# The merge's first gate tile projected inside the last pair of heads of the forgetting attention

## The chip, the cores and the metric

The kernel runs on one core of one Trainium2 chip. Its time is that of one execution on the device, in microseconds (us); of three runs the median was 3015.84 us. A profile was taken of one further execution.

## The reference, cut to what matters

Two layers follow each other on 1024 tokens of width 1024, all in float32. The first layer is a hybrid. It normalises its input into `u`, projects it into many parts, and runs an SSD (state space) branch and a forgetting attention of 16 heads beside each other. Then it merges the two:

```
proj = u @ w_in                       # z_att, q, k, v, g_raw, ... are columns of proj
o = forgetting_attention(q, k, v, logf)
y_att = o * silu(z_att)
gates = sigmoid(g_raw + gate_bias)
g_ssd, g_att = split(gates, 2)
merged = g_ssd * (y_ssd @ w_proj_ssd) + g_att * (y_att @ w_proj_att)
h = h + rmsnorm(merged @ w_out, norm_post)
```

The second layer (another mixture of attentions and a gated projection) follows and is not touched.

## The kernel before, in words

The kernel goes through phases that follow each other: `lead_phase`, `ssd_phase`, `ssd_out_phase`, `fox_phase` (the forgetting attention), `merge_phase`, `post_phase`, `mixers_phase`, `tail_phase`. Each phase is a block with one instruction list for each engine, and the engines come together between two blocks. Inside a block they wait for each other by semaphores alone, and each list runs in the order in which it is written.

**Products.** Every projection is a product of three float32r terms (high by high, high by low, low by high), lines 79 to 81. A weight tile has 128 columns of a 1024 x 1024 matrix, so one output tile of 128 x 1024 takes two halves of 512 columns, 8 slices `k` of the contraction and 3 terms: 48 matmuls of 128x512.

**Weights.** All weight tiles come in one long order through two buffers (class `Weights`). SyncE (SP) loads a tile into `w_raw` (L126), GpSimd (POOL) splits it into `w_hi` (L135) and `w_lo` (L137), TensorE (PE) waits for that split. POOL may split a tile when the tile two places ahead of it in the order has been given back, which ScalarE (ACT) does with `act.sem_inc(W.used, 1)`. Loads and splits run two tiles ahead of use, over the borders of phases. So the first two tiles of the merge are loaded and split by the code of `fox_phase`.

**The forgetting attention** works on eight pairs of heads. In a pair there are 14 steps `x` (`units`): 5 blocks of keys for the first 512 queries, then 9 blocks for the second 512. In step x PE writes the scores of step x+1 (L1201, L1203, L1208), ACT takes their exponential (`f_exp`, L1350), DVE adds that up (`f_sum`, L1461), and PE multiplies the exponential of step x with the values (L1254). Between scores and values of a step PE works off its share of projections for the next pair, or of the gate `z` of the present one (`share`, `share_of`, `part`). In the last pair only the 16 pieces of `z` are left (`Z0` and `Z1`, 8 slices each). They stand four to a step in steps 5 to 8. ACT copies them out (`empty`, L1340) and takes their Silu in step 9 (L1388). A projection goes to the two banks of PSUM from column 3072 (`FB`), in turn. At the end of a half stands the sum over partitions (`sums`, L1263).

**The merge** has eight output tiles `f`. For f below 6 there are three products, n = 0 (gate of the SSD branch, columns 0 to 1023 of PSUM), n = 1 (gate of the attention, 1024 to 2047) and n = 2 (attention output by `w_proj_att`, 2048 to 3071). The gates of the last two f were projected earlier. Every half of a product adds one to the semaphore `unit`. ACT first takes over what the last pair left in PSUM (L1601, L1602), then fetches the attention's output `yatt` from memory and makes the eight high parts of it (`m_yhi`, L1611), fetching the second four on the way (L1615). DVE makes the low parts (`m_ylo`, L1651). The product n = 2 of f = 0 waits for all of them (`lo_ok`). Only behind those eight copies does ACT's list come to the sigmoids of the gates, L1629, and to the lines that give the weight tiles back:

```
for f in range(KT):
    for n in range(2):
        for h in range(2):
            if f < FULL:
                act.wait_ge(unit, 6 * f + 2 * n + h + 1)
                if h == 1:
                    act.sem_inc(W.used, 1)        # L1623
```

Below, "the merge's tiles 0, 1, 2" are the first three weight tiles of the merge in this order: (f, n) = (0, 0), (0, 1), (0, 2).

Of the kernel before, what the change touches and what calls it, by code (L numbers as in the profile page):

```python
# [15 lines left out]
KT = D // P  # L16
# [8 lines left out]
HALVES = [(META, META + 512), (META + 512, L)]  # L25
# [120 lines left out]
def least(eng, sem, n):  # L146

    if not isinstance(n, int) or n > 0:
        eng.wait_ge(sem, n)
# [872 lines left out]
def fox_phase(nc, K, u_hi, u_lo, fm):  # L1022
# [5 lines left out]
    PAIRS = ATT_H // 2  # L1028
    units = [(0, kb) for kb in range(5)] + [(1, kb) for kb in range(9)]
    NU = len(units)  # L1030
# [15 lines left out]
    G1, Q0, G2, Q1, K0, K1, K2, Z0, Z1, V0, V1, V2, G0 = range(13)  # L1046
# [9 lines left out]
        share.append(rest[:n])  # L1056
        rest = rest[n:]
    assert not rest and len(share) == NU
    share_of = lambda x, more: [it for it in share[x] if more or it[0] in (Z0, Z1)]

    turn_of = lambda u, more: u if more else (G1, G2, Z0, Z1).index(u)
    index = lambda p, u, more=True: p * NP + PRE + turn_of(u, more)
    with ExitStack() as ctx:
        sb = lambda n, sh, dt=F32: ctx.enter_context(nc.sbuf_tensor(n, sh, dt))
        W = K.W
# [27 lines left out]
        place = lambda r, u, more=True: PRE - r + turn_of(u, more)  # L1093
        ahead = lambda p, x: isinstance(p, int) and p == PAIRS - 1 and x >= 5
        score_bank = lambda p, x: MX if ahead(p, x) and x % 2 == 1 else ST
        nc_src = K.s["nc"].rearrange("(g j) l -> g j l", j=2)
        row_src = K.s["ech"].rearrange("(g j) a l -> g j a l", j=2)
        y_dst = K.s["yatt"]
# [49 lines left out]
        def _(pe):  # L1148
            def part(p, r, u, k, more=True):

                a, b = cols[u]
                n = 4 * p + 3 + tile[u] if more else 4 * p + 3
                if isinstance(p, int) and p < 0 and u in lows:
                    n = tile[u]
                w = n % 2 if isinstance(p, int) else (1 + (tile[u] if more else 0)) % 2
                if k == 0:
                    if not (isinstance(p, int) and (p, u) == (-1, Q1)):
                        free_bank(p, u, more)
                    if u in starts:
                        W.wait(pe, 0, 0, n)  # L1160
                last = gemm_k(nc, u_bank(p, r, u, more, b - a), W.hi[:, w], W.lo[:, w],
                              u_hi[:, k, a:b], u_lo[:, k, a:b], k)
                if k == KT - 1:
                    last.then_inc(proj_mm, 1)

            def free_bank(p, u, more=True):

                if more and u - 2 in lows:
                    pe.wait_ge(proj_low, p * 5 + 5 + lows.index(u - 2) + 1)
                else:  # L1170
                    least(pe, proj_act, index(p, u, more) - 1)

            def turn_values(p, r, u, more=True):

# [68 lines left out]
            def values(p, x, more):  # L1243
                h, kb = units[x]
                n, q0 = rows(h, kb), first(h, kb) - 512 * h
                if kb == 0:
                    pe.wait_ge(o_ok, p * 2 + h + 1)
                if x == 0:
                    pe.wait_ge(proj_act, index(p - 1, G0) + 1)
                if x in (4, 13):  # L1250
                    pe.wait_ge(proj_act, index(p, G1 if x == 4 else G2, more) + 1)
                pe.wait_ge(exp_ok, p * NU + x + 2)
                for j in range(2):
                    last = nc.tensor.matmul(ps[64 * j:64 * j + 64, OB + q0:OB + 512], V[0:n, kb, j],  # L1254
                                            pt[0:n, x % 2, j, q0:512], start=(kb == 0), stop=(kb == 4 + 4 * h))
                last.then_inc(pv_ok, 1)
# [9 lines left out]
            def one(p, r, more, after):  # L1266
                for x in range(NU):
                    if x + 1 < NU:
                        scores(p, r, x + 1)
                    elif more:  # L1270
                        scores(p + 1, 1 - r, 0)
                    if x < 2:
                        maxima(p, r, 8 + x)
                    if more and x in AT_STEP:
                        maxima(p + 1, 1 - r, AT_STEP[x])
                    if x == 2:
                        turn_maxima(p, 1)
                    if more and x == 9:
                        turn_maxima(p + 1, 0)
                    if x == 1:  # L1280
                        sums(p - 1, 1)
                    if x == 6:
                        sums(p, 0)
                    if x < 2:
                        turn_values(p, r, (G1, G2)[x], more)
                    for u, k in share_of(x, more):
                        part(p, r, u, k, more)
                    values(p, x, more)
                if more:
                    turn_values(p, r, G0)  # L1290
                else:
                    sums(p, 1)
# [235 lines left out]
def merge_phase(nc, K, u_hi, u_lo, fm):  # L1528


    with ExitStack() as ctx:
# [40 lines left out]

        @block.tensor
        def _(pe):
            for f in range(KT):
                for n in range(3) if f < FULL else [2]:
                    t = 3 * f + n if f < FULL else 3 * FULL + f - FULL
                    W.wait(pe, 0, 0, t)
                    if n < 2:
                        pe.wait_ge(sig_ok, 4 * f + 2 * n + 2)  # L1580
                    else:
                        if f == KT - 1:
                            pe.wait_ge(sig_ok, 4 * FULL + 2)
                        pe.wait_ge(g2_ok, 2 * f + 2 if f < KT - 1 else 2 * f)
                        if f == 0:
                            pe.wait_ge(lo_ok, KT)
                    wl, wh = W.lo[:, t % 2], W.hi[:, t % 2]
                    for h in range(2):
                        if n < 2:
                            act_hi = lambda k: u_hi[:, k, META + 512 * h:META + 512 * (h + 1)]  # L1590
                            act_lo = lambda k: u_lo[:, k, META + 512 * h:META + 512 * (h + 1)]
                        else:
                            act_hi = lambda k: y_hi[:, k, 512 * h:512 * (h + 1)]
                            act_lo = lambda k: y_lo[:, k, 512 * h:512 * (h + 1)]
                        o = (1024 * n if n < 2 else out_bank(f)) + 512 * h
                        gemm(nc, ps[:, o:o + 512], wh, wl, act_hi, act_lo).then_inc(unit, 1)

        @block.scalar
        def _(act):
            act.sem_inc(sig_ok, 4)  # L1600
            nc.scalar.activation(den, ps[:, 2560:3072], ACT.Copy).then_inc(taken, 1)  # L1601
            nc.scalar.activation(num, ps[:, 2048:2560], ACT.Copy).then_inc(taken, 1)  # L1602
            for k in range(4):
                act.dma_start(raw[:, k], K.s["yatt"][k]).then_inc(y_in[k], 16)
            for k in range(2):
                act.dma_start(pssd[:, k], K.s["pssd"][k]).then_inc(p_in[k], 16)
            for k in range(KT):
                act.wait_ge(y_in[k % 4], 16 * (k // 4 + 1))
                if k == KT - 1:
                    act.wait_ge(last_ok, 3)  # L1610
                nc.scalar.activation(y_hi[:, k], raw[:, k % 4], ACT.Copy).then_inc(hi_ok, 1)  # L1611
                if 1 <= k <= 4:
                    act.wait_ge(lo_ok, k)
                    n = 512 if k == 4 else T
                    act.dma_start(raw[:, k - 1, 0:n], K.s["yatt"][k + 3][:, 0:n]).then_inc(y_in[k - 1], 16)  # L1615
            act.wait_ge(b_in, 16)
# [7 lines that stand above are left out]
                        else:  # L1624
                            act.wait_ge(early_in, 16)
                        if f >= 1:
                            act.wait_ge(g1_ok if n == 0 else g2_ok, 2 * f if n == 0 else 2 * f + 2)
                        src = ps[:, 1024 * n + 512 * h:1024 * n + 512 * (h + 1)] if f < FULL else early[:, 2 * (f - FULL) + n, 512 * h:512 * (h + 1)]
                        nc.scalar.activation((sa if n else sg)[:, 512 * h:512 * (h + 1)], src, ACT.Sigmoid, bias=bias[:, KT * n + f:KT * n + f + 1]).then_inc(sig_ok, 1)  # L1629
                if f >= 1:  # L1630
                    store(act, f - 1)
                act.wait_ge(unit, units_to(f + 1))
                act.sem_inc(W.used, 1)
            store(act, KT - 1)
            for f in (KT - 2, KT - 1):
                act.wait_ge(stored[f % 2], 64)
# [1344 lines left out]
```

## Time and profile before

| | |
|---|---|
| median of three runs | 3015.84 us (3015.16 to 3017.47) |
| profiled execution, its own time | 3019.91 us |
| profiled execution, span from first to last instruction | 3018.1 us |
| mean granted TensorE clock, share of full | 0.973 |
| PE busy | 2861.2 us, 95% of the span |
| DVE busy | 1754.9 us, 58% |
| ACT busy | 1075.6 us, 36% |
| POOL busy | 904.8 us, 30% |
| last pair of heads, on PE | about 1519 to 1563 us |
| merge, on PE | from 1564.19 to about 1790 us |

Times inside a profile are us from the start of its span. A line such as L1254 is a line of the kernel's program. "[1.10 <-ACT f_exp L1350]" behind an instruction means that its engine had been idle for 1.10 us, and that the exponential of L1350 ended this. PEld is the load of weights into the array, which runs beside the matmuls. A name with a q, like ACTq, is the instruction queue of that engine: what it does without computing, such as raising a semaphore. PEclk is the TensorE clock that was granted, as a share of full speed.

### The profile page before, as it was taken

What the parts mean: (1) busy time and instruction counts of PE and PEld (TensorE: products, weight loads), DVE (VectorE), ACT (ScalarE), POOL (GpSimd) and SP (SyncE); (2) the same over time, 40 slices, a digit from 0 to 9 for tenths busy, and PEclk for the clock granted to TensorE, in tenths of its full rate; (3) what the DMA queues carried; (4) which work ended last, traced back from release to release, by engine and by line L of the source; (5) the groups of instructions that cost most, each with busy time, mean ns of one, the idle gap of its engine ahead of it and who ended that gap; (6) DMA issues with size and microseconds to landing.
All of it is one profiled execution on the core that took longest, in us unless ns stands there. A gap on an engine that the chain in (4) does not pass through costs nothing. (4 is left out here: it accounts for less than half of the span.)

```text
span 3018.1 us, 39163 instructions
## 1 busy us (share of the span) xinstructions
PE 2861.2 (95%) x15384; PEld 2124.7 (70%) x15384; DVE 1754.9 (58%) x2614; ACT 1075.6 (36%) x1763; POOL 904.8 (30%) x531
## 2 busy tenths in 40 slices
PE   6999999999997999999999989889999999998898
PEld 5879797977786777777768867656666655554677
DVE  5787878783203444444451135757766777776366
ACT  4342525252101332333341013356666544333132
POOL 2233333333662211111113325422221322130355
PEclk7999999999998999999999999989999999999899
DMA  4232424236331111111123234310111101111634
GB/s 160 58 81 70 84 70 85 70 71 222 113 122 53 47 43 50 47 50 50 50 92 106 76 137 157 108 44 28 36 42 51 56 24 55 55 46 67 231 89 112
DMA packets 114358, 242.02 MB, mean 80 GB/s; under 512 B 8832, under 2 KB 52608, under 8 KB 114176
## 3 DMA queue, kind: packets, MB, share of 16 engines
q1 hardware_dynamic: 64720, 179.22, 18.3%
q10 hardware_dynamic: 49456, 60.30, 6.9%
q8 instruction: 123, 2.02, 0.3%
q14 instruction: 59, 0.48, 0.1%
HBM read 195.38 MB, written 44.11 MB: 79 GB/s over the span
## 5 line engine op out<-in xcount | busy, mean ns | idle before, releaser
L135 POOL TENSOR_SCALAR w_hi<-w_raw 128x1024 fp32r<-128x1024 f32 x212 | 246.1, 1161 | 1553.9 <-ACTq L1325 525.3
L79 PE MATMUL psum<-u_hi,w_hi 128*128 128x512 f32 (+2 forms) x1728 | 631.0, 365 | 13.7 <-PEq L46 5.1
L80 PE MATMUL psum<-u_lo,w_hi 128*128 128x512 f32 (+2 forms) x1728 | 615.7, 356 | 0.0
L81 PE MATMUL psum<-u_hi,w_lo 128*128 128x512 f32 (+2 forms) x1728 | 613.6, 355 | 0.0
L137 POOL TENSOR_TENSOR w_lo<-w_raw,w_hi 128x1024 fp32r<-128x1024 f32 x212 | 542.0, 2556 | 17.7
L79 PEld LDWEIGHTS psum<-u_hi,w_hi 128*128 128x128 f32 x1728 | 328.0, 190 | 69.5 <-issue 27.7
L80 PEld LDWEIGHTS psum<-u_lo,w_hi 128*128 128x128 f32 x1728 | 328.1, 190 | 32.8 <-issue 1.9
L81 PEld LDWEIGHTS psum<-u_hi,w_lo 128*128 128x128 f32 x1728 | 327.7, 190 | 33.3
L79 PE MATMUL psum<-h_hi,w_hi 128*128 128x512 f32 x640 | 277.7, 434 | 18.3 <-DVE h_lo L1804 9.8
L81 PE MATMUL psum<-h_hi,w_lo 128*128 128x512 f32 x640 | 254.0, 397 | 0.0
L80 PE MATMUL psum<-h_lo,w_hi 128*128 128x512 f32 x640 | 253.6, 396 | 0.0
L2448 DVE TENSOR_TENSOR a_exp<-psum,a_strips 128x1024 f32<-128x1024 f32 x128 | 156.4, 1222 | 131.8 <-PE psum L2156 130.4
L2308 ACT ACTIVATE a_exp<-a_exp 128x1024 f32<-128x1024 f32 x128 | 135.6, 1059 | 240.0 <-DVE a_exp L2448 239.9
L79 PEld LDWEIGHTS psum<-h_hi,w_hi 128*128 128x128 f32 x640 | 122.1, 191 | 96.0 <-issue 63.1
L1350 ACT ACTIVATE f_exp<-psum 128x1024 f32<-128x1024 f32 (+4 forms) x112 | 82.2, 734 | 192.9 <-PE psum L1208 94.0
L81 PEld LDWEIGHTS psum<-h_hi,w_lo 128*128 128x128 f32 x640 | 122.1, 191 | 28.1
L80 PEld LDWEIGHTS psum<-h_lo,w_hi 128*128 128x128 f32 x640 | 122.5, 191 | 25.7 <-issue 5.1
L1446 DVE CUSTOM_DVE_ANT_0 f_junk<-psum,f_decay,f_max 128x512 f32<-128x512 f32 (+2 forms) x96 | 60.3, 665 | 133.9 <-PE psum L1231 120.6
L79 PE MATMUL psum<-t_hi,w_hi 128*128 128x512 f32 x256 | 110.0, 430 | 16.2 <-DVE t_lo L2788 9.8
L603 ACT ACTIVATE decay<-decay,ssd_small 128x128 f32<-128x128 f32 x256 | 78.4, 388 | 101.3 <-DVE decay L803 97.0
L79 PE MATMUL psum<-yo_hi,w_hi 128*128 128x512 f32 x256 | 100.8, 394 | 6.0 <-DVE yo_lo L1006 3.4
L81 PE MATMUL psum<-t_hi,w_lo 128*128 128x512 f32 x256 | 102.4, 400 | 0.0
(386 smaller groups left out, 5223.4 us busy)
## 6 DMA issues: line engine op xcount, KB each, us to landing
w_raw<-in_w_all SPq DMA_DIRECT2D x212, 512.0 KB, 3.7
sums_rows<-s_acs ACTq DMA_DIRECT2D x32, 512.0 KB, 8.7
a_strips<-in_strips SPq DMA_DIRECT2D x12, 960.0 KB, 6.6
f_decay<-s_nc SPq DMA_DIRECT2D x16, 520.0 KB, 5.6
s_y<-conv_out ACTq DMA_DIRECT2D x16, 512.0 KB, 2.9
yo_raw<-s_y ACTq DMA_DIRECT2D x8, 1024.0 KB, 10.5
x_tok<-in_x SPq DMA_DIRECT2D x8, 512.0 KB, 7.3
s_xT<-xT SPq DMA_DIRECT2D x8, 512.0 KB, 6.0
```

Of the source, the lines that this page charges most:

```text
L79: nc.tensor.matmul(out, w_hi[:, k], a_hi, start=(k == 0 and first), stop=False)
L80: nc.tensor.matmul(out, w_hi[:, k], a_lo, start=False, stop=False)
L81: return nc.tensor.matmul(out, w_lo[:, k], a_hi, start=False, stop=(k == kk - 1 and final))
L135: self.nc.gpsimd.tensor_scalar(self.hi[:, r], self.raw[:, r], 1.0, 1.0, ALU.mult, ALU.mult).then_inc(self.hi_done, 1)
L137: self.nc.gpsimd.tensor_tensor(self.lo[:, r], self.raw[:, r], self.hi[:, r].bitcast(F32), ALU.subtract).then_inc(self.ready, 1)
L603: last = nc.scalar.activation(seg[:, d % 3, r], seg[:, d % 3, r], ACT.Exp, scale=-1.0, bias=sm[:, g, 0, d, r:r + 1])
L1350: nc.scalar.activation(pt[0:n, x % 2, :, q0:512], src[:, :, q0:512], ACT.Exp, scale=0.125).then_inc(exp_ok, 1)
L1446: last = nc.vector.tensor_tensor_reduce(out=junk[:, j, o:o + e - a], in0=ps[:, MX + 512 * j + o:MX + 512 * j + o + e - a], in1=ncb[:, j, a ...
L2308: nc.scalar.activation(pt[:, X % 3], pt[:, X % 3], ACT.Exp, scale=0.125).then_inc(exp_ok, 1)
L2448: tt(pt[:, X % 3], ps[:, score_bank(X):score_bank(X) + 1024].rearrange("p (j c) -> p j c", j=2), strip, ALU.add).then_inc(add_ok, 1)
```

## The change

The 16 pieces of `z` of the last pair move from steps 5 to 8 into steps 2 to 5, four to a step. The first gate tile of the merge, (f, n) = (0, 0), is projected in the last pair, in 16 pieces of three matmuls, two pieces to a step in steps 6 to 13, between scores and values. It goes to the two banks from column 3072 and stays there until the merge. The merge's PE list no longer has that product; it raises `unit` by the product's two counts at its start. ACT reads the first sigmoid from column 3072. No other list is changed.

```
-    share_of = lambda x, more: [it for it in share[x] if more or it[0] in (Z0, Z1)]
+    share_of = lambda x, more: share[x] if more else parts([Z0, Z1])[4 * (x - 2):4 * (x - 2) + 4] if x >= 2 else []
...
+        gate_bank = lambda h: ps[:, FB + 512 * h:FB + 512 * h + 512]
+        gate_parts = [(h, k) for h in range(2) for k in range(KT)]
+        GATE_AT = {x: gate_parts[2 * (x - 6):2 * (x - 6) + 2] for x in range(6, NU)}
...
+            def merge_gate(p, h, k):
+
+                a, b = HALVES[h]
+                if k == 0:
+                    if h == 0:
+                        W.wait(pe, 0, 0, 4 * PAIRS)
+                    pe.wait_ge(proj_act, index(p, Z1, False) + 1)
+                gemm_k(nc, gate_bank(h), W.hi[:, 0], W.lo[:, 0], u_hi[:, k, a:b], u_lo[:, k, a:b], k)
...
                     for u, k in share_of(x, more):
                         part(p, r, u, k, more)
+                    if not more:
+                        for h, k in GATE_AT.get(x, []):
+                            merge_gate(p, h, k)
                     values(p, x, more)
...
         @block.tensor
         def _(pe):
+            pe.sem_inc(unit, 2)
             for f in range(KT):
-                for n in range(3) if f < FULL else [2]:
+                for n in (range(3) if f else (1, 2)) if f < FULL else [2]:
...
-                        src = ps[:, 1024 * n + 512 * h:1024 * n + 512 * (h + 1)] if f < FULL else early[:, 2 * (f - FULL) + n, 512 * h:512 * (h + 1)]
+                        o = 3072 if (f, n) == (0, 0) else 1024 * n
+                        src = ps[:, o + 512 * h:o + 512 * (h + 1)] if f < FULL else early[:, 2 * (f - FULL) + n, 512 * h:512 * (h + 1)]
```

## Rows read from the trace of the kernel before

**Rows 1.** Busy time by engine in stretches of the last pair and the merge's start.

```profile
core 0: us, PE busy (x) PEld busy (x) DVE busy (x) ACT busy (x) POOL busy (x), PEclk, DMA share, GB/s
1519.00:1532.50 13.50, 12.40 (x123) 6.98 (x121) 10.33 (x18) 6.29 (x15) 3.31 (x2) 1.00 0.05 20
1532.50:1554.00 21.50, 21.50 (x108) 12.61 (x108) 10.70 (x11) 7.28 (x9) 0.48 (x1) 1.00 0.04 13
1564.10:1586.70 22.60, 22.47 (x96) 17.95 (x96) 16.64 (x12) 12.69 (x14) 4.21 (x2) 1.00 0.69 268
```

**Rows 2.** What PE waited for, 1510 to 1600 us (in total, times, longest).

```profile
PE psum L1254 <- ACT f_exp L1350: 3.0, 2, 1.9
```

**Rows 3.** The same view, 1590 to 1790 us.

```profile
PE psum L79 <- DVE m_pssd L1666: 2.0, 1, 2.0
```

**Rows 4.** PE in order of time, last pair: start, duration, line, shape, idle before.

```profile
1532.40 0.29 PE L1254 MATMUL psum<-f_exp,f_v 16*64 16x16 f32 x4 [1.10 <-ACT f_exp L1350]
...
1550.05 0.25 PE L1208 MATMUL psum<-maskq,halfid 64*128 64x48 bf16 x4
1550.23 0.50 PE L79 MATMUL psum<-u_hi,w_hi 128*128 128x512 f32 x1
...
1553.22 1.08 PE L1254 MATMUL psum<-f_exp,f_v 128*64 128x512 f32 x4
...
1555.06 0.26 PE L1208 MATMUL psum<-maskq,halfid 64*128 64x64 bf16 x4
1555.25 1.08 PE L1254 MATMUL psum<-f_exp,f_v 128*64 128x512 f32 x4
...
1560.56 0.68 PE L1254 MATMUL psum<-f_exp,f_v 128*64 128x272 f32 x4 [1.91 <-ACT f_exp L1350]
...
1562.17 1.08 PE L1263 MATMUL psum<-f_sum,ones 128*64 128x512 f32 x4
```

**Rows 5.** ACT in order of time, steps 9 to 11 of the last pair.

```profile
1556.22 1.28 ACT L1388 ACT_TABLE_LOAD   x1
...
1559.88 0.93 ACT L1350 ACTIVATE f_exp<-psum 128x544 f32<-128x544 f32 x2
```

**Rows 6.** PE in order of time: first gate matmul, last before tile 2, tile 2's first.

```profile
1564.19 0.47 PE L79 MATMUL psum<-u_hi,w_hi 128*128 128x512 f32 x1 [0.95 <-ACTq L1600]
...
1586.27 0.39 PE L81 MATMUL psum<-u_hi,w_lo 128*128 128x512 f32 x1
1587.47 0.50 PE L79 MATMUL psum<-m_yhi,w_hi 128*128 128x512 f32 x1 [0.81 <-POOL w_lo L137]
```

**Rows 7.** POOL in order of time: splits of the merge's tiles 0 and 2.

```profile
1520.01 2.39 POOL L137 TENSOR_TENSOR w_lo<-w_raw,w_hi 128x1024 fp32r<-128x1024 f32 x1
...
1582.41 1.69 POOL L135 TENSOR_SCALAR w_hi<-w_raw 128x1024 fp32r<-128x1024 f32 x1 [25.38 <-ACTq L1623]
1584.18 3.24 POOL L137 TENSOR_TENSOR w_lo<-w_raw,w_hi 128x1024 fp32r<-128x1024 f32 x1
```

**Rows 8.** Line L1623, 1560 to 1600 us: its count, duration, first and last start.

```profile
L1623 ACTq EVENT_SEMAPHORE  x2: 17/17/17, 1582.2 to 1586.7; - x2
```

**Rows 9.** ACT and DVE in order of time, start of the merge.

```profile
1564.09 0.60 ACT L1601 ACTIVATE fox_last<-psum 128x512 f32<-128x512 f32 x1 [2.32 <-PEq L1063]
...
1582.09 1.06 ACT L1611 ACTIVATE m_yhi<-m_raw 128x1024 fp32r<-128x1024 f32 x1 [0.16 <-DMA m_raw<-s_yatt]
...
1579.42 5.75 DVE L1651 TENSOR_TENSOR m_ylo<-m_raw,m_yhi 128x1024 fp32r<-128x1024 f32 x4 [1.89 <-ACT m_yhi L1611]
```

**Rows 10.** PE in order of time, behind two long idle times of later phases.

```profile
1799.76 0.77 PE L79 MATMUL psum<-h_hi,w_hi 128*128 128x512 f32 x1 [9.75 <-DVE h_lo L1804]
1800.32 0.63 PE L80 MATMUL psum<-h_lo,w_hi 128*128 128x512 f32 x1
...
1805.32 0.44 PE L79 MATMUL psum<-h_hi,w_hi 128*128 128x512 f32 x1
...
2840.60 0.80 PE L79 MATMUL psum<-t_hi,w_hi 128*128 128x512 f32 x1 [6.41 <-POOL w_lo L137]
...
2846.86 0.40 PE L79 MATMUL psum<-t_hi,w_hi 128*128 128x512 f32 x1
```

**Rows 11.** Busy time and granted clock around the first of them.

```profile
1795.00:1800.00 5.00, 0.24 (x1) 0.27 (x2) 1.03 (x2) 1.26 (x2) 0.00 (x0) 0.52 0.71 213
1800.00:1805.00 5.00, 5.00 (x12) 3.48 (x13) 3.51 (x6) 3.33 (x6) 0.00 (x0) 0.50 0.98 345
1805.00:1810.00 5.00, 5.00 (x23) 4.08 (x22) 0.83 (x2) 1.74 (x2) 0.00 (x0) 0.96 1.03 396
```

## The prediction

> **What bounds the kernel now.** I read the busy time of the stretches around the border of the two phases first, then what PE waited for, then each engine in order of time. In the stretches the reader is to see that PE has next to nothing free where the change puts work: 12.40 of 13.5 us busy, then 21.50 of 21.5 us, and 22.47 of 22.6 us in the two gate products [rows 1]. The table of waits says the same from the other side: in the whole of the last pair PE stood still twice, 3.0 us together, each time for an exponential of ACT [rows 2]. In order of time these are 1.10 us ahead of the values of step 4 and 1.91 us ahead of those of step 11 [rows 4]. The second is the price of ACT's Silu: from 1556.22 to 1559.88 us ACT loads a table, computes, and loads a table again, and the exponential of step 11 stands behind that [rows 5]. So the last pair has about 3 us of holes on PE, and the moved product is much more than that.
>
> The second thing to read is what starts the merge's tile 2, the product that follows the two gate tiles. PE runs from 1564.19 to 1586.27 us (start of the last matmul), and starts tile 2 at 1587.47 us, released by POOL's split of its weights [rows 6]. That split began at 1582.41 us after 25.38 us of idleness and was released by ACT's line L1623 [rows 7], whose first execution is at 1582.2 us [rows 8]. The semaphore `unit` already stood at two when the first gate tile was through, at about 1564.19 + 48 x 0.232 = 1575.3 us. L1623 came 6.9 us later, since it stands in ACT's list behind the eight copies `m_yhi`, the last of which starts at 1582.09 us [rows 9]. Tile 2 is thus held by a chain that begins with the merge and that PE's gate products merely lie beside: entry, fetch of `yatt`, eight copies on ACT, L1623, split on POOL.
>
> **The change part by part.** The pace: 96 matmuls, 95 intervals between 1564.19 and 1586.27 us, so 0.2324 us each, 11.16 us for a tile [rows 6]. A group of 12 matmuls put between scores and values costs more than 12 such intervals: from 1550.23 to 1553.22 us, 2.99 us, 0.20 us above 2.79 [rows 4]. Without a group, scores and values follow by 0.19 us (1555.06 to 1555.25), with one the group follows by 0.18 us, so 2.99 us is what a group adds. A group of 6, as the gate has it, is then 2.99 - 6 x 0.2324 = 1.60 us.
>
> *z pieces into steps 2 to 5.* Steps 2, 3 and 4 get a group of 12 each, step 5 keeps one: 3 x 2.99 = 8.97 us, less the 1.10 us hole of step 4, which they fill: +7.87.
>
> *Steps 6 to 8.* A group of 6 in the place of one of 12: 3 x (1.60 - 2.99) = -4.17, which leaves +3.70.
>
> *Steps 9 to 13.* Five new groups of 6: +8.00, which makes +11.70. The hole of step 11 closes: the exponential of step 10 moves by 3.70 us with its scores, and the Silu and the exponential of step 11 with it, while PE gets to the values of step 11 about 8.5 us later than it would without its old wait. So -1.91, and PE leaves the last pair **9.8 us later**. The last instruction of the pair, the sum of L1263, starts at 1562.17 us now [rows 4].
>
> The new waits cost nothing. The weights of the gate tile were split by 1520.01 + 2.39 = 1522.4 us [rows 7], before step 1. The wait for Z1 to be copied out stands in step 6 behind the values of step 5, the scores of step 7 and the sum, more than 3 us after Z1's last matmul, and the copy takes 0.60 us. Behind it on PE the whole pair is queued, so it would show at once. DVE and ACT are under half and a third busy in the middle stretch, 10.70 and 7.28 of 21.5 us [rows 1], so steps of about 3.7 us on PE still cover an exponential and a sum. The bounds of this part: below, that PE's rows hide room, taken up as a rival; above, about 2 us if the exponentials come late in the shortened steps 6 to 8. I take 9.8, because each term is a distance between rows.
>
> *The merge loses a product.* From its entry (ACT's first copy at 1564.09 us [rows 9]) the chain to tile 2 runs as before, 23.4 us to 1587.47. Nothing in ACT's, SP's or POOL's list is changed: `unit` is raised earlier, but L1623 isn't reached earlier. So the removed 11.16 us bring **nothing**; they turn into a wait. PE is through with tile 1 at 11.4 us and idle until 23.4 us, **12 us**. If the weights were no obstacle, `m_ylo` would be: its last one ends at 1579.42 + 5.75 = 1585.17 us [rows 9], 2.3 us ahead of the present start.
>
> *The clock behind that wait.* This hole is longer than any that the last pair has now. In the stretch that ends a hole of 9.75 us the granted clock is 0.52 and then 0.50 of full, which is the level of 1.2 GHz, and 0.96 in the stretch after it [rows 11]. The twelve matmuls from 1799.76 to 1805.32 us take 5.56 us instead of 2.79, that is +2.8; the fifteen from 2840.60 to 2846.86, behind 6.41 us of idleness, take 6.26 instead of 3.49, again +2.8 [rows 10]. The trace has no such hole at this place; the bounds are 0 and a whole tile at the low pace (48 x 0.195, 0.195 being the surplus of one interval, 9.4 us), and I take **+2.8 us** from these two, the nearest rows in length.
>
> Nothing later takes it back: in the remaining merge PE waits once, for 2.0 us [rows 3], so it sets the pace there, and everything behind moves along. The read from column 3072 in place of column 0 and the semaphore raised by PE cost nothing that a row shows.
>
> The sum is 9.8 + 0 + 2.8 = **+12.6 us**. The profiled execution would have a span of 3030.7 us and a time of 3032.5 us. That execution is 4.1 us above the median of the runs, so for the median I add the 12.6 to 3015.84: **3028.4 us**.
>
> One rule of the Trainium skill speaks against this reading of PE as full. *Perfetto Trace Analysis*, section "Identifying the Most-Contended Engine", says that the busy share of matmuls is a poor measure of headroom since matmuls are pipelined, and that the share of weight loads is to be used. By it the 21.5 us stretch, with 12.61 us of loads, has room that the gate products with 17.95 of 22.6 do not have. I don't follow it, because scores and values come in pairs of narrow matmuls that lower the loads without freeing the array, and because the groups of 12 in that stretch run at the pace of the gate products.
>
> **The rivals.**
>
> *Hidden room.* The share of loads is 0.59 in the middle stretch and 0.79 in the gate products [rows 1]. If that difference were free time, (1 - 0.587 / 0.794) x 21.5 = 5.6 us of the pieces would vanish: +7.0, 3022.8 us. For it: the ends of matmuls are modelled. Against: the groups go at the full pace of the gate products [rows 4, 6]. 6%.
>
> *The clock doesn't fall*, or falls and comes back within a few matmuls: +9.8, 3025.6 us. Against it stand both holes of rows 10. 8%.
>
> *Tile 2 is let go by the early counts.* If POOL's split came early, tile 2 would start with the last `m_ylo`, 2.3 us earlier: +10.3, 3026.1 us. It needs L1623 to come before the copies, against rows 8. 5%.
>
> *More is lost in the last pair* (exponentials late in steps 6 to 8) or the clock stays low for more matmuls: +14.5, 3030.3 us. For it: 16 exponentials and sums share a shorter time. 9%.
>
> *The last pair swallows the pieces: not slower.* If PE is paced there by the circle of scores, exponential and values, then its rows are spaced by ACT, and the 48 matmuls and their seams ride along. The pair then ends when it does now, and only the clock's 2.8 us are added: 3018.6 us, no measurable change. It decides if the pair grows by less than 3.2 us. For it: 3.0 us of PE's waits there are for exponentials [rows 2]. Against: those 3.0 us are all of them. 5%. The same with tile 2 freed as well gives about 3016 us. That the time falls by over 0.2% needs still more; 2%.
>
> That the change doesn't do what it says I leave at nothing: its pieces are whole instructions in PE's list.
>
> **How the numbers follow.** A measurement of this kernel tells about 0.2%, 6.0 us, from no change. The forecast has 65% (3025.9 to 3030.4 us by itself). Its neighbours at 3022.8, 3025.6, 3026.1 and 3030.3 us are all slower by more than 6.0 us too: 65 + 6 + 8 + 5 + 9 = 93%. No change has 5%, faster 2%. The range 3022.0 to 3031.5 holds these five and leaves out less than 2 in 10.
>
> **What would show it.** In the trace after: the first matmul of the merge about 9.8 us later than 1564.19; no wait of PE at steps 4 and 11; a wait of PE of about 12 us before tile 2, ended by POOL's `w_lo`; L1623 for the first time again 18.1 us after ACT's first copy; and some twelve matmuls of tile 2 at 0.43 us from start to start, with a granted clock of 0.5. A wait before tile 2 below 5 us, or a last pair grown by less than 5 us, would prove the forecast wrong; so would a wait that ends at once with `m_ylo`.

## The result, and the profile after

The changed kernel takes **3028.61 us** (median of seven runs, 3027.66 to 3028.85), the kernel before 3017.00 us beside it. The ratio is 1.0036 with a 95% interval of 1.0024 to 1.0047, that is 7 to 14 us slower. By the medians it is 11.6 us more, where 12.6 us were forecast.

The profiled executions differ by less, 3027.1 against 3018.1 us of span. The one of before happened to reach the last pair later: its first scores (512 columns, step 0 of that pair) start at 1518.97 us, those of the kernel after at 1517.29 us. To compare the place of the change, I count from these scores. The last of tile 2's 48 matmuls starts 79.29 us behind them before and 90.43 us after, so **11.1 us** are lost between these two points. Each of these numbers comes from one profiled execution of its kernel.

PE in the last pair and the merge's start, in order of time, answers to [rows 4, 6] (start, duration, engine, line, operation, tiles, shape, count, idle time before):

```profile
1549.52 0.50 PE L79 MATMUL psum<-u_hi,w_hi 128*128 128x512 f32 x1
...
1551.10 1.08 PE L1266 MATMUL psum<-f_exp,f_v 128*64 128x512 f32 x4
...
1569.77 1.08 PE L1275 MATMUL psum<-f_sum,ones 128*64 128x512 f32 x4
1571.48 0.47 PE L79 MATMUL psum<-u_hi,w_hi 128*128 128x512 f32 x1 [0.63 <-ACTq L1616]
...
1582.45 0.39 PE L81 MATMUL psum<-u_hi,w_lo 128*128 128x512 f32 x1
1595.29 0.76 PE L79 MATMUL psum<-m_yhi,w_hi 128*128 128x512 f32 x1 [12.45 <-DVE m_ylo L1668]
1595.85 0.63 PE L80 MATMUL psum<-m_ylo,w_hi 128*128 128x512 f32 x1
...
1598.84 0.40 PE L81 MATMUL psum<-m_yhi,w_lo 128*128 128x512 f32 x1
1599.07 0.40 PE L79 MATMUL psum<-m_yhi,w_hi 128*128 128x512 f32 x1
```

The reader is to see two things here. Between the last matmul of tile 1 and the first of tile 2 PE stands still for 12.45 us. And the first eight matmuls of tile 2 start 0.43 to 0.56 us apart, those behind 1598.84 us 0.23 us.

What PE waited for from 1510 to 1620 us answers to [rows 2] (in total, times, longest):

```profile
PE psum L79 <- DVE m_ylo L1668: 12.4, 1, 12.4
PE psum L79 <- ACTq L1616: 0.6, 1, 0.6
```

In the last pair PE no longer waits at all: the 3.0 us of waits for exponentials are gone. One wait of 12.4 us stands in the merge instead. ACT's entry into the merge answers to [rows 9], the line that gives the first tiles back to [rows 8], and POOL's split of tile 2 to [rows 7]:

```profile
1571.23 0.60 ACT L1617 ACTIVATE fox_last<-psum 128x512 f32<-128x512 f32 x1 [4.96 <-PEq L1063]
```

```profile
L1639 ACTq EVENT_SEMAPHORE  x3: 17/17/17, 1589.5 to 1619.3; - x3
```

```profile
1589.74 1.04 POOL L135 TENSOR_SCALAR w_hi<-w_raw 128x1024 fp32r<-128x1024 f32 x1 [43.28 <-ACTq L1639]
1590.87 3.19 POOL L137 TENSOR_TENSOR w_lo<-w_raw,w_hi 128x1024 fp32r<-128x1024 f32 x1
```

The line comes 18.3 us after the entry (1589.5 - 1571.23), as in the kernel before (1582.2 - 1564.09 = 18.1), though `unit` stood at two from the start. The split ends at 1594.06 us (1590.87 + 3.19), and DVE's low parts end last. The view of `m_ylo` (minimum, median and maximum duration in ns) shows one of the eight stretched to 3.36 us:

```profile
L1668 DVE TENSOR_TENSOR m_ylo<-m_raw,m_yhi x8: 1218/1224/3358, 1576.3 to 1591.8; 128x1024 fp32r<-128x1024 f32 x8
```

The stretched one is the last: it starts at 1591.8 us, beside POOL's subtraction of 3.19 us, and ends at about 1595.2 us, just ahead of tile 2's first matmul. The granted clock in and behind the wait answers to [rows 11] (busy time by engine, PEclk, share and rate of the DMA):

```profile
1589.00:1595.20 6.20, 0.00 (x0) 0.00 (x0) 6.16 (x4) 5.50 (x7) 5.05 (x3) 0.50 0.02 2
1595.30:1598.80 3.50, 3.50 (x8) 2.77 (x9) 3.50 (x2) 0.00 (x0) 3.42 (x2) 0.50 0.39 139
1598.90:1604.00 5.10, 5.10 (x24) 4.20 (x23) 1.72 (x3) 0.00 (x0) 0.00 (x0) 1.00 0.30 103
```

### The profile page after: what moved, and what is told of

The parts are those of the page before. It is cut to its first block and busy times, and to the rows that moved or that the text cites. A ratio compares the mean times of both kernels' runs of the same rounds, so it can differ in the third digit from the quotient of the medians.

```text
span 3027.1 us, 39164 instructions
## 1 busy us (share of the span) xinstructions
PE 2861.4 (95%) x15384; PEld 2124.0 (70%) x15384; DVE 1757.4 (58%) x2614; ACT 1075.2 (36%) x1763; POOL 903.1 (30%) x531
## 5 line engine op out<-in xcount | busy, mean ns | idle before, releaser
L79 PE MATMUL psum<-h_hi,w_hi 128*128 128x512 f32 x640 | 278.6, 435 | 19.9 <-DVE h_lo L1821 10.3
L80 PE MATMUL psum<-t_lo,w_hi 128*128 128x512 f32 x256 | 102.1, 399 | 0.0
## 6 DMA issues: line engine op xcount, KB each, us to landing
yo_raw<-s_y ACTq DMA_DIRECT2D x8, 1024.0 KB, 10.3
```

The lines of the kernel that those rows point to most:

```text
L79: nc.tensor.matmul(out, w_hi[:, k], a_hi, start=(k == 0 and first), stop=False)
L80: nc.tensor.matmul(out, w_hi[:, k], a_lo, start=False, stop=False)
```

## The experiments

Nine more kernels were run, in three groups: e1, e2, e3 and e5, then e4, e6 and e7, then e8 and e10. All ratios are to the kernel before in the same group. Its median was 3017.00 us beside the kernel after, and 3017.79, 3019.32 and 3018.43 us in the three groups, so kernels of different groups are to be compared by their ratios and not by their medians. This table is worked out from the traces. "Entry" is ACT's first copy of the merge, counted from the first scores of the last pair. "Tile 2" is its first matmul counted from the entry, and "end" the start of its last matmul counted from the scores. These three columns come from one profiled execution of each kernel.

| kernel | median, us | ratio (95%) | entry | tile 2 | end |
|---|---|---|---|---|---|
| before | | 1 | 45.12 | 23.38 | 79.29 |
| after | 3028.61 | 1.0036 (1.0024 to 1.0047) | 53.94 | 24.06 | 90.43 |
| e1, z pieces early alone | 3016.92 | 0.9996 (0.9987 to 1.0005) | 45.00 | 23.87 | 79.70 |
| e2, gate product left out | 3019.66 | 1.0007 (0.9998 to 1.0016) | 44.90 | 23.58 | 80.62 |
| e3, gate product twice | 3024.26 | 1.0024 (1.0015 to 1.0033) | 53.94 | 24.02 | 88.73 |
| e5, the wait filled | 3025.11 | 1.0024 (1.0014 to 1.0034) | 53.93 | 24.37 | 89.08 |
| e4, tile given back first | 3030.58 | 1.0041 (1.0028 to 1.0053) | 53.94 | 25.70 | 92.96 |
| e6, next gate first | 3028.15 | 1.0032 (1.0019 to 1.0045) | 53.94 | | |
| e7, before, tile back early | 3015.73 | 0.9988 (0.9979 to 0.9997) | 45.00 | 23.52 | 79.18 |
| e8, next gate first, no wait | 3015.97 | 0.9988 (0.9979 to 0.9997) | 53.94 | 23.68 | 88.37 |
| e10, z from step 4 | 3017.94 | 0.9997 (0.9988 to 1.0006) | 45.41 | 23.16 | 79.23 |

In e6 and e8 the product (1, 0) runs ahead of (0, 2). Where the table says "tile 2" for e8, it is the first matmul of (0, 2).

**e1: the z pieces alone.** The kernel before, with

```
-    share_of = lambda x, more: [it for it in share[x] if more or it[0] in (Z0, Z1)]
+    share_of = lambda x, more: share[x] if more else parts([Z0, Z1])[4 * (x - 2):4 * (x - 2) + 4] if x >= 2 else []
```

> The kernel before with one part of the change alone: the z pieces of the last pair stand in steps 2 to 5, the gate product stays in the merge. Theory (the last pair's length is PE's work plus its holes, the merge's start is untouched): the 1.10 us hole of step 4 closes, the one of step 11 stays, the steps 6 to 8 become short and may open a small new wait; 1 us less than before, 3016, and tile 2 again 23.4 us after the merge's entry. Rival (the last pair is paced by exponentials and sums): steps 6 to 8 now stand bare, so PE waits there several us and the time rises by 2 to 4 us.

No change that can be told (0.9996), and tile 2 at 23.87 us. The entry comes only 0.12 us earlier, not 1.0. Neither theory had the reason, which the end of the pair shows (the values of step 11 and the sum; then the clock):

```profile
1556.92 0.99 PE L1254 MATMUL psum<-f_exp,f_v 128*64 128x272 f32 x4 [2.05 <-ACT f_exp L1350]
...
1559.17 1.98 PE L1263 MATMUL psum<-f_sum,ones 128*64 128x512 f32 x4
```

```profile
1555.00:1558.00 3.00, 1.08 (x12) 0.36 (x12) 2.59 (x4) 2.16 (x3) 0.00 (x0) 0.86 0.00 0
1558.00:1561.00 3.00, 3.00 (x22) 0.99 (x16) 0.37 (x2) 0.19 (x1) 0.00 (x0) 0.50 0.23 87
1561.00:1564.00 3.00, 2.52 (x8) 1.92 (x7) 1.36 (x1) 1.09 (x2) 0.00 (x0) 0.50 0.47 143
```

With its steps from 6 on bare, PE has 1.08 us of work from 1555 to 1558 us, and the clock falls to 0.50. The sum takes 1.98 us where it took 1.08 [rows 4]. So the step from the kernel before to the kernel after has to be read with e2 and e3; the moved z pieces are no loss and no gain.

**e2: the gate product left out.** The kernel after, with

```
-                    if not more:
-                        for h, k in GATE_AT.get(x, []):
-                            merge_gate(p, h, k)
```

> The kernel after with the 48 matmuls of the moved gate product left out altogether, in the last pair and in the merge (its gate is then whatever lies in PSUM). So 11.16 us of PE's work fewer than before. Theory (the start of tile 2 hangs on the chain of copies, not on the gate products): tile 2 starts about 24 us after the merge's entry as in the kernel after, with some 12 us of waiting before it and a slow clock behind it; the last pair is as long as in e1; in all 0 to 2 us MORE than before, although 11 us of work are gone. Rival (the removed product is worth its length in the merge, and the loss comes from the last pair alone): 11 to 12 us less than before, 3005.

With 48 matmuls fewer than in the kernel before it is not faster: 1.0007 (0.9998 to 1.0016), and 80.62 us to the end of tile 2 against 79.29. Against e1, which has the same last pair and differs by the gate product in the merge, it is 0.9 us later at that point. The rival's 0.996 lies far outside the interval. Its wait before tile 2 in PE's table of waits:

```profile
PE psum L79 <- DVE m_ylo L1665: 9.3, 1, 9.3
```

It is 9.3 and not 12 us, since the clock was already low when tile 1 began and PE came to the wait later. In the six kernels that leave ACT's order as it is (before, after, e1, e2, e3, e5), tile 2 starts 23.4 to 24.4 us after the entry, whatever PE is given or spared ahead of it.

**e3: the gate product in both places.** The kernel before, whose last pair has the z pieces and the gate pieces of the kernel after:

```
+                    if not more:
+                        for h, k in GATE_AT.get(x, []):
+                            merge_gate(p, h, k)
```

> The last pair as in the kernel after, with the gate pieces in it, but the merge as in the kernel before, which projects the same gate tile once more and uses that. Theory: the last pair grows by 8.8 us as in the kernel after, the merge runs as before without a hole before tile 2: +8.8 us, 3025.8. The kernel after is only 2 to 3 us above this, though it does 11.16 us less work. Rival (the moved product costs little in the last pair): within 4 us of before.

1.0024 (1.0015 to 1.0033), 7.2 us by the interval's middle. The entry is at 53.94 us to the hundredth as in the kernel after, 8.82 us behind the kernel before. The gate product that the merge does again costs next to nothing beside that: tile 2 starts 24.02 us after the entry, where it is 24.06 in the kernel after. The wait before tile 2 is down to 1.4 us, and with the clock up the end is at 88.73 us, 1.7 us **earlier** than in the kernel after, which does 11.16 us less work.

```profile
PE psum L79 <- DVE m_ylo L1666: 1.4, 1, 1.4
```

**e5: idle work in the wait.** The kernel after, with

```
+                    if (f, n) == (0, 1):
+                        for j in range(48):
+                            nc.tensor.matmul(ps[:, 512 * (j // 24):512 * (j // 24) + 512], u_hi[:, j % KT, META:META + P],
+                                             u_hi[:, j % KT, META + 512:META + 1024], start=(j % 24 == 0), stop=(j % 24 == 23))
```

> The kernel after with 48 idle matmuls (high parts of u against themselves, result unused) behind tile 1, in the hole before tile 2. 48 x 0.232 = 11.1 us, so about 1.3 us of the 12.45 us hole stay. Theory (the hole costs a fall of the clock on top): the granted clock stays at 1.0, the first eight matmuls of tile 2 run at 0.23 us instead of 0.43, and the kernel is 1.7 us faster than after, 3026.9, though it does 11 us more work. Rival (the clock has no part in it): same as after, 3028.6.

The 48 useless matmuls cost nothing: the ratio is 1.0024 (1.0014 to 1.0034) against 1.0036 (1.0024 to 1.0047) for the kernel after. The intervals overlap, so the times alone don't show it to be faster; the traces show where 1.35 us are gained. A wait of 1.7 us is left, this time ended by POOL's split, and the clock is at full level through tile 2's start:

```profile
PE psum L79 <- POOL w_lo L137: 1.7, 1, 1.7
```

```profile
1583.00:1594.30 11.30, 11.18 (x49) 8.76 (x47) 9.30 (x8) 8.12 (x9) 3.54 (x2) 1.00 0.49 171
1595.80:1600.80 5.00, 4.94 (x22) 4.10 (x23) 2.00 (x2) 0.00 (x0) 3.86 (x3) 1.00 0.29 105
```

From the first to the last start of tile 2 it takes 10.78 us; in the kernel after 12.43 us. That is 1.65 us for the clock. Tile 2 itself starts 0.3 us later than in the kernel after, so 1.35 us arrive at the end.

**e4: the tile given back first.** The kernel after, with

```
+            act.wait_ge(unit, 2)
+            act.sem_inc(W.used, 1)
...
-                            if h == 1:
+                            if h == 1 and (f, n) != (0, 0):
```

the first two lines ahead of ACT's fetches.

> The kernel after, with ACT giving the weight tile 0 back at the start of the merge, ahead of the copies, so that POOL splits tile 2 early. Theory A (after the change two things end together, the split and the low parts, and the split stretches the last low part to 3.36 us): tile 2 starts when the last low part is done, now not stretched, about 21.5 to 22.5 us after entry instead of 24.06; 1.5 to 2.5 us faster than after, 3026.5. Theory B (the place of the line that gives the tile back is what holds tile 2): tile 2 follows tile 1 at 11.4 us, 12 to 14 us faster than after, 3015. Theory C (the earlier load of a further tile delays the fetch of the attention's output): as slow as after or slower.

Theory C. The wait is now longer, 14.1 us, still ended by `m_ylo`, and tile 2 starts 25.70 us after entry, 1.6 us later than in the kernel after. The ratio, 1.0041 (1.0028 to 1.0053), can't be told from that kernel's. POOL's split of tile 2 is out of the way, over 15 us ahead:

```profile
1575.66 1.76 POOL L135 TENSOR_SCALAR w_hi<-w_raw 128x1024 fp32r<-128x1024 f32 x1 [30.84 <-DMA w_raw<-in_w_all]
1577.50 2.42 POOL L137 TENSOR_TENSOR w_lo<-w_raw,w_hi 128x1024 fp32r<-128x1024 f32 x1
...
1589.74 1.04 POOL L135 TENSOR_SCALAR w_hi<-w_raw 128x1024 fp32r<-128x1024 f32 x1 [9.83 <-ACTq L1641]
1590.87 3.19 POOL L137 TENSOR_TENSOR w_lo<-w_raw,w_hi 128x1024 fp32r<-128x1024 f32 x1
```

But the split of the tile behind it took its place beside the last low parts, and the fetches landed later. One more load of weights runs beside them; that it is what delays them was not tested by itself. ACT's fifth copy starts 16.3 us after entry, against 15.1 in the kernel after.

```profile
1585.91 1.06 ACT L1629 ACTIVATE m_yhi<-m_raw 128x1024 fp32r<-128x1024 f32 x1 [3.45 <-DMA m_raw<-s_yatt]
```

So the place of the line was no longer the only holder of tile 2: behind it stands the fetch with its copies.

**e6: the next gate product into the wait.** The kernel after, with the early giving back of e4, the same for tile 1 between the fourth and the fifth copy, and the order of products and of weight tiles (0, 1), (1, 0), (0, 2), (1, 1):

```
+            order = [(f, n) for f in range(KT) for n in (range(3) if f < FULL else [2])]
+            order[2], order[3] = order[3], order[2]
```

> The kernel after, with the gate tile (1, 0) projected ahead of (0, 2), in the wait that the change opened, and the weight tiles 0 and 1 given back ahead of the copies and between the fourth and the fifth. Theory: the 11.16 us of work fill the hole, (0, 2) starts at about 22.7 to 24 us after entry, the clock doesn't fall; 10.5 to 12.5 us faster than after, 3016 to 3018, so about the kernel before: the last pair grew by 8.8 us, the merge now gives back 11.16 us less a rest of the hole. If the last pair's growth were no real cost but only an effect of the trace's modelling, it would come out 8 us or more below before. If the fetch of the attention's output is delayed by the earlier loads of weights, 2 to 4 us above before.

The theory missed: 1.0032 (1.0019 to 1.0045), no gain that can be told from 1.0036. PE's table of waits names the cause at once, a wait that I had left in front of (1, 0):

```profile
PE psum L79 <- ACT m_sg L1652: 12.2, 1, 12.2
```

The product waits for the sigmoid of (0, 0), which guarded columns 0 to 1023 when that gate still lay there. It stands in ACT's list behind the same eight copies. One wait of 12 us had been exchanged for another.

**e8: the same without that wait.**

```
-                        pe.wait_ge(sig_ok, 4 * f + 2 * n + 2)
+                        if (f, n) != (1, 0):
+                            pe.wait_ge(sig_ok, 4 * f + 2 * n + 2)
```

> The kernel e6 with one wait of PE fewer: (1, 0) no longer waits for the sigmoid of (0, 0), which it doesn't need, since that gate lies in the columns from 3072. In e6 that wait stood in the place of the wait for the low parts (12.2 us), so nothing was filled. Theory: now (1, 0) runs from 11.4 to 22.6 us after entry, (0, 2) starts at about 24.5 us, when the last low part is there, and the clock stays up. Counted from the first scores of the last pair, both products are through at 53.9 + 24.5 + 11.2 = 89.6 us, against 79.3 + 11.2 = 90.5 in the kernel before: 1 us less than before and 12 us less than after, 3017. If the last pair's growth were not the cost, it would be 8 us or more below before; if nothing can fill the wait, it stays at +10 us.

3015.97 us, 0.9988 (0.9979 to 0.9997). By the ratios that is about 14 us below the kernel after, and 3.6 us below the kernel before by the middle of the interval (1 to 6). The wait is down to 0.9 us with the clock at full level throughout:

```profile
PE psum L79 <- DVE m_ylo L1678: 0.9, 1, 0.9
```

```profile
1575.00:1587.00 12.00, 12.00 (x54) 9.72 (x53) 8.93 (x7) 4.25 (x4) 4.33 (x2) 1.00 1.01 404
1587.00:1599.00 12.00, 11.05 (x49) 8.70 (x48) 9.42 (x7) 7.84 (x9) 7.64 (x4) 1.00 0.44 160
```

The last pair is as long as in the kernel after (53.94 us to the entry). With both (1, 0) and (0, 2) projected, the last matmul starts at 88.37 us; for as much work the kernel before comes to 79.29 + 11.16 = 90.45. What was wrong with the change was thus not that the product stands in the last pair, but that nothing stood in its place in the merge. e6, which differs from e8 by the one wait, shows that the early givings back and the order alone bring nothing.

This doesn't make the moved product a gain. e7, which comes next and leaves the product in the merge, has the same ratio.

**e7: before, with the tile given back early.** The kernel before, the z pieces as in e1, and the giving back of the merge's tile 0 put between the fourth and the fifth copy:

```
+                if k == 4:
+                    act.wait_ge(unit, 2)
+                    act.sem_inc(W.used, 1)
```

> The kernel before, with the z pieces in steps 2 to 5 and the weight tile 0 given back between the fourth and the fifth copy. The gate product stays in the merge. Theory: POOL has tile 2 split before tile 1 is through, so the 0.81 us wait before tile 2 goes as well; with e1's gain 1 to 2 us less than before, 3015, and the fastest of all kernels. Rival: the split beside the low parts slows DVE by the shared port or takes DMA time from the fetch, and tile 2 starts no earlier: as e1.

3015.73 us, 0.9988 (0.9979 to 0.9997), with e8 the lowest. POOL's split of tile 2 starts 14.8 us after entry:

```profile
1578.10 1.04 POOL L135 TENSOR_SCALAR w_hi<-w_raw 128x1024 fp32r<-128x1024 f32 x1 [30.61 <-ACTq L1611]
```

There is no wait before tile 2 any more: its first matmul follows the last of tile 1 at the pace. In the trace only 0.1 us of this arrive at the end of tile 2 (79.18 against 79.29), because the clock fell at the end of the pair as in e1 and made tile 1 late. So the median's gain is larger than what this trace places here, and I can't name the rest. In the two traces, 2.0 us of it lie behind tile 2: from the start of its last matmul to the end of the span it is 1417.8 us, against 1419.8 before.

**e10: z from step 4 on.** As e7, with the z pieces spread over the steps 4 to 8.

```
+    spread = {4: (0, 3), 5: (3, 6), 6: (6, 9), 7: (9, 12), 8: (12, 16)}
+    share_of = lambda x, more: share[x] if more else parts([Z0, Z1])[slice(*spread.get(x, (0, 0)))]
```

> The kernel before, the 16 z pieces spread over steps 4 to 8 (3, 3, 3, 3, 4) in place of 5 to 8, and the weight tile 0 given back between the fourth and the fifth copy; the gate product stays in the merge. In e1 and e7, with z in steps 2 to 5, the clock fell to 0.5 at the end of the last pair and took back the 1.10 us of step 4. Theory: here PE stays busy up to step 8 as in the kernel before, the clock stays at 1.0 through the end of the pair, the hole of step 4 closes (-1.1) and the wait before tile 2 too (-0.8): end of tile 2 at 77.4 us from the pair's first scores against 79.3; about 2 us below before, 0.9993, at the edge of what can be measured. Rival (the clock falls anyway once the steps are bare): the same 79.2 as e7.

The rival: 0.9997 (0.9988 to 1.0006), the end at 79.23 us. The clock fell here too, although 13 of the 16 z pieces still stand in steps 5 to 8. From 1554 to 1563 us the mean granted clock is 0.62:

```profile
1554.00:1563.00 9.00, 6.61 (x41) 3.21 (x38) 3.82 (x6) 3.73 (x7) 0.00 (x0) 0.62 0.18 57
```

## Why the prediction was right

It named 12.6 us; 11.6 were measured, with 7 to 14 in the interval. That the median itself, 3028.61 us, lies 0.2 us from the 3028.4 forecast is luck. The sum started from 3015.84 us, the median of three runs of the kernel before, and seven runs give 3017.00. The terms, too, were off in both directions. Its steps one by one:

**The last pair has no room.** Right. Forecast were 9.8 us more on PE. From the first scores to the last sum it is 1569.77 - 1517.29 = 52.48 us against 1562.17 - 1518.97 = 43.20 [rows 4], so 9.3. A group of six adds 1.58 us (1549.52 to 1551.10), forecast 1.60, and both holes are filled. e3 shows the growth by itself.

**From the last sum to the entry.** I left this at its old length. It shrank from 1.92 to 1.46 us, so that the entry moved by 8.8 us only. I think that a store of attention output, issued 1.7 us before the last PE instruction's end then and 4.8 us before it now, no longer reaches into the meeting of the engines; that was not tested.

**The merge gives nothing back.** Right, and the point on which the sign hangs. The line that gives the tile back kept its place, 18.3 us after entry where it was 18.1, and e2 shows that even with the product gone from everywhere no time is saved. The end of the wait was not the one that I named: `m_ylo` in place of the split, at 24.06 in place of 23.4 us. The fetches landed later (ACT's second copy 8.5 us after entry, 7.7 before), and POOL's subtraction stretched the last low part. The rival "let go by the early counts" would have given 10.3 us; e4 shows that an early split alone doesn't free tile 2: it started 1.6 us later, not earlier.

The prediction also said that a wait ending at once with `m_ylo` would prove it wrong, and the wait did end with `m_ylo`. What that sign was to catch is a tile 2 let go early, at about 21 us, by a split that no longer held it; the split ended 22.8 us after entry (1594.06 - 1571.23), close to its old place. So the holder was named rightly, and the engine that came last by about 1 us was not. The two end so close together that it changes from kernel to kernel: POOL's split comes last in before, e1 and e5, the low parts in after, e2 and e3.

**The clock.** Right as a mechanism, too large: eight slow matmuls, 3.55 us instead of 8 x 0.232 = 1.86, so 1.7 us in place of 2.8. Behind the holes of [rows 10] there were 12 and about 13, though this hole is the longest of the three; why it cost least is open. e5 shows the term at work, with 1.65 us.

9.3 - 0.5 + 0.7 + 1.7 = 11.2 us, against the 11.1 that the two traces show from the first scores to the end of tile 2.

**Hidden room.** The rule of the Trainium skill that I weighed, on the share of weight loads as the measure of headroom (*Perfetto Trace Analysis*, "Identifying the Most-Contended Engine"), would have made the pair's growth 5.6 us smaller. The runs decide against reading it so here. In the stretch from 1532.5 to 1554 us the loads take 0.59 of the time. The 48 added matmuls are 11.16 us of work at the full pace, and the pair grew by 9.3 us after they had filled 3.0 us of waits, so they took 12.3 us in all and nothing of them was hidden.

## What to carry to other kernels

Work that PE does while a chain on other engines runs is cover, not cost: taking it away gains nothing before the chain ends, and moving it to where PE is full costs its whole length. Look for what releases the next instruction and follow that release back to the line in the other engine's list; a count that is raised earlier doesn't help if the line that passes it on stands behind eight copies. Where a product is moved out of a cover, other work that doesn't need the chain has to take its place, and every wait ahead of it has to be read again.

## What the runs showed of the hardware

The clock fell in the last pair when its steps were thinned out, without a single long wait: in e1 the longest is 2.05 us, and the granted clock was 0.50 from 1558 to 1564 us, behind three microseconds with 1.08 us of work. In the kernel before, with one wait of 1.91 us and 1.09 us of work in the three microseconds from 1558 to 1561 us, it stayed at 1.00. In e10 it fell with the longest wait at 1.91 us and 1.76 us of work in three. Here are the row of the kernel before and that of e10; the one of e1 (1555 to 1558 us) stands above. I can't say what tells them apart. Each kernel has one trace, so it may be the execution as well as the kernel.

```profile
1558.00:1561.00 3.00, 1.09 (x16) 0.70 (x16) 2.05 (x3) 2.78 (x4) 0.00 (x0) 1.00 0.00 0
```

```profile
1555.00:1558.00 3.00, 1.76 (x18) 0.85 (x18) 2.13 (x5) 1.66 (x4) 0.00 (x0) 0.65 0.00 0
```

A subtraction of 128x1024 on DVE, 1.22 us by itself, took 3.36 us beside a subtraction of 3.19 us on POOL, which by itself takes about 2.4 us (2.39 us in [rows 7]). When the end of a chain lies on DVE, a split on POOL that overlaps that end is part of the chain.
